# Issuing ScalarE's last expert-weight loads before the first two gathers of a mixture-of-experts layer instead of after them

## The chip, the cores and the metric

The program runs on 1 core of one Trainium2 chip. The core has TensorE (PE, matrix products), VectorE (DVE), ScalarE (ACT), GpSimd (POOL) and SyncE (SP), which run side by side and wait for each other only through semaphores, and 16 DMA engines that all queues share. The metric is the device time of one execution in microseconds (us): 2251.23 us, the median of 3 runs (2248.44 to 2254.84).

## The reference

256 tokens of width 1024 (plus 256 context tokens) pass through two blocks of two layers each. The first block has attention and a dense feed-forward part. Each layer of the second block has a mixer (attention beside a convolution, or beside pooling) and a mixture of experts; the change is in the latter. Cut to what matters:

```
def second_block(...):
    for i in range(2):
        x = x + g1 * mixer_i(...)                      # layer 0 also updates ctx
        hx = modulate(rmsnorm(x, ln2_g[i]), sh2, sc2)
        if i == 1:  x = x + g2 * moe(hx)               # 256 tokens
        else:       out = moe(concat(hc, hx)); ...     # 512 tokens: ctx and x

def moe(h):                                            # 32 experts in 4 groups of 8
    g_sel = argmax(h @ grp_w + grp_b)                  # one group for each token
    e_p, e_i = top_k(softmax(expert logits of that group), 2)
    wts = group probability * e_p / sum(e_p)
    # tokens sorted by expert; for each expert e:
    hid = silu(xb @ w_gate[e]) * (xb @ w_up[e])        # xb: the tokens of expert e
    y   = (hid @ w_down[e]) * wt                       # scattered back and added
```

Everything is float32. `w_gate[e]` and `w_up[e]` are 1024 x 512 and `w_down[e]` is 512 x 1024, 2 MB each, so one layer's experts are 32 x 6 MB of weights.

## The kernel before

**The ring.** Weights stream through a ring of 6 tiles in SBUF, 2 MB each. SyncE issues the loads (`load`, line 2317) in a fixed order; a load into a tile waits until TensorE has released that tile (`used`). A mixture-of-experts layer starts with gate and up of expert 0, then gate 1, up 1, down 0, gate 2: six tiles. The seventh load waits for the products of expert 0.

**Tiles outside the ring.** For experts 17 and 18 (`MID = 8`, line 56) and down of expert 16, four (layer 0) or five (layer 1) weight tiles are not loaded through the ring but by ScalarE into free memory outside it (`spare_pieces`, line 2188; `spare_load`, line 2304). `down_a` is one piece of 2 MB in the memory of the transposed tokens XT. `gate_b` has a piece of 1 MB in `modacc` and one of 1 MB in `xn`. In layer 0 `gate_a` has a piece of 1.5 MB and one of 0.5 MB (at column 7168, part of the memory that holds rows of tokens on their way out). The other pieces are loaded earlier, beside the projection before the layer.

**The start of the layer, in order.** TensorE makes the router's logits from XT (`pe_logits`, line 1474) and turns XT back into rows of tokens (`pe_token`, line 1508). ScalarE copies these rows out of PSUM and stores them in `tokens_d` in DRAM (`act_token`, line 1517; 512 KB a store, four in layer 0 and two in layer 1), which increments `token_stored`. VectorE picks the experts and makes the list of tokens (`dve_moe`, line 1763; `routed`). GpSimd waits for the stores and for `routed`, and then issues an indirect DMA for each expert that gathers its 64 rows (256 KB) from `tokens_d` into `Xg` (`pool_moe`, line 1964, `gather`, line 1970); the first two go out at once, each later one when TensorE has turned the rows in its buffer (`x_turned`). TensorE, after six products that only keep it busy (`pe_awake`, line 428, called at line 1608), waits for the first gather (`tokens_in`, line 1585), turns the rows (`turn_x`, line 1549), and multiplies by gate and up of expert 0 (`gate_up`, line 1558).

**ScalarE around the change** (`act_moe`, line 1673): the exponentials of the router, then a wait until both of the first gathers have landed (lines 1682 and 1683), then the last loads of tiles outside the ring (`down_a`, the second piece of `gate_b`, and in layer 0 the second piece of `gate_a`), then the experts. SyncE's queue, ScalarE's and GpSimd's are separate (q1, q10 and q0 in the profile) and are served by the same 16 DMA engines.

Of the kernel before, what the change touches and what calls it, by code (L numbers as in the profile page):

```python
# [196 lines left out]
def build(nc, ins, out):  # L197
    ctx = ExitStack()
    with ctx:
# [52 lines left out]
        def area(off, *shape):  # L252
            n = int(np.prod(shape))
            assert off + n <= ARENA, (off, n)
            a = arena[:, off:off + n]
            if len(shape) == 2:
                return a.rearrange("p (a b) -> p a b", a=shape[0])
            if len(shape) == 3:
                return a.rearrange("p (a b c) -> p a b c", a=shape[0], b=shape[1])
            return a  # L260
# [60 lines left out]
        def tile_used(eng, tile, i=0):  # L321
            eng.wait_ge(used[tile.slot], use(tile, i) + 1)
# [114 lines left out]
        def act_root_table(act):  # L437

            act.activation(small[:, 15:16], C("eps"), ACT.Sqrt)
# [1061 lines left out]
        def mid_used(eng, tile):  # L1501

            if tile.slot is None:
                eng.wait_ge(tile.done, tile.done_at)
            else:
                tile_used(eng, tile)
# [161 lines left out]
        def combine_order(tiles):  # L1668
            return range(tiles)

            return (2, 3, 0, 1)[4 - T:] if T == 4 else (0, 1)

        def act_moe(act, m, after=None):
            s, b0, T = m.s, m.b, m.tiles
            act.wait_ge(s.group_top, b0.group_top + 1)
            for t in range(T):
                act.activation(m.gexp[:, t, :], m.logits[:, t, 0:EG], ACT.Exp, bias=m.ngtop[:, t:t + 1],
                               accum_out=m.gsum[:, t:t + 1]).then_inc(s.group_exp, 1)
            act.wait_ge(s.expert_gap, b0.expert_gap + 1)
            act.activation(m.ratio, m.gap, ACT.Exp).then_inc(s.expert_exp, 1)  # L1680
            act.sem_inc(s.y_copied, 2)
            for u in range(2):
                act.wait_ge(s.gathered[u], b0.gathered0 + 16)
            spare_load(act, m, "down_a", 0)
            spare_load(act, m, "gate_b", 1)
            if m.l == 0:
                spare_load(act, m, "gate_a", 1)

            def x_out(u, done):
                act.copy(XgT[:, u, :], PS[:, 4 + u, :]).then_inc(done, 1)  # L1690

            def swish_gate(u, done):
                act.activation(swish[CAP:P, :], PS[0:CAP, u, :], ACT.Silu).then_inc(done, 1)  # L1693

            def y_out(u, done):
                act.copy(Yo[:, u, :], PS[:, 2 + u, :]).then_inc(done, 1)  # L1696

            def gate_out(u, gate, i=0):
                tile_used(act, gate, i)
                swish_gate(u, s.swish)  # L1700

            def rows_out(u, dn, i=0, first=False):
                tile_used(act, dn, i)
                if not first:
                    act.wait_ge(s.y_stored[u], b0.y_stored0 + i * 16)
                y_out(u, s.y_copied)

            W, last = m.T, NE // 2 - 1
            gate_out(0, W.head[0])
            gate_out(1, W.body[0])  # L1710
            rows_out(0, W.body[2], first=True)
            gate_out(0, W.body[3])
            rows_out(1, W.body[5], first=True)


            def both(i, B):
                gate_out(1, B[0], i)
                rows_out(0, B[2], i)
                gate_out(0, B[3], i)
                rows_out(1, B[5], i)  # L1720

            def middle(M):
                for u, gate, dn in ((1, M.gate_a, M.down_a), (0, M.gate_b, M.down_b)):
                    mid_used(act, gate)
                    swish_gate(u, s.swish)
                    mid_used(act, dn)
                    act.wait_ge(s.y_stored[1 - u], b0.y_stored0 + MID * 16)
                    y_out(1 - u, s.y_copied)

            with act.Fori(1, MID) as i:  # L1730
                both(i, W.body)
            middle(m.mid)
            with act.Fori(MID + 1, last) as i:
                both(i, W.rest)
            act.wait_ge(s.routed, b0.routed + 2)
            extra = act.value_load(m.regs[0:1, OVER:OVER + 1], min_val=0, max_val=m.over)
            gate_out(1, W.tail[0])
            for u in range(2):
                tile_used(act, W.tail[2 + u])
                act.wait_ge(s.y_stored[u], b0.y_stored0 + last * 16)  # L1740
                y_out(u, s.y_copied)
            o = m.o
            with act.If(extra > 0):
                with act.Fori(0, extra) as i:
                    act.wait_ge(o.step, i * STEPS + X_TURNED)
                    x_out(0, o.step)
                    act.wait_ge(o.step, i * STEPS + GATE_UP)
                    swish_gate(0, o.step)
                    act.wait_ge(o.down, i + 1)
                    act.wait_ge(s.y_stored[0], b0.y_stored0 + NE // 2 * 16)  # L1750
                    y_out(0, o.step)
                    act.wait_ge(o.y_stored, (i + 1) * 16)
            if T == 4:
                act_root_table(act)
            act.wait_ge(s.weights_ready, b0.weights_ready + 1)
            for n, t in enumerate(combine_order(T)):
                act.wait_ge(s.fetched[n], (b0.fetched0, b0.fetched2)[n // 2] + 16)
                act.activation(fetched[n][:, 0, :], fetched[n][:, 0, :], ACT.Copy, scale=m.wts[:, 0, t:t + 1])\
                   .then_inc(s.weighted, 1)
                if after:  # L1760
                    after(n)
# [421 lines left out]
        def eighths(off, n):  # L2183
# [6 lines left out]
                 down_a=[(area(0, 4, D), 0)],  # L2190
# [4 lines left out]
                 down_a=[(area(0, 4, D), 0)],  # L2195
# [97 lines left out]
        def expert(w, l, e, k):  # L2293

            return w[l, bass.ds(e, 1), :, :].rearrange("a (p k) n -> p (a k) n", k=k)

        def spare_source(part):

            name, half = part.split("_")
            return {"gate": ("ex_gate_2", KD, 2 * MID + 1 + (half == "b")),  # L2300
                    "up": ("ex_up_2", KD, 2 * MID + 1 + (half == "b")),
                    "down": ("ex_down_2", 4, 2 * MID + (half == "b"))}[name]

        def spare_load(eng, m, part, *which):

            tile = m.spare[part]
            name, k, e = spare_source(part)
            src = expert(ins[name], m.l, e, k)
            for n in which:
                piece, first = tile.pieces[n]  # L2310
                eng.dma_start(piece, src[:, first:first + piece.shape[1], :]).then_inc(tile.loaded, 16)
# [326 lines left out]
        def _(act):  # L2638
# [124 lines left out]
            def first_sum(n):  # L2763
                if n == 1:
                    act_norm_tile(act, L1.nx, 0)
            act_moe(act, moes[0], after=first_sum)
            norm_tile_out(act, L1.nx, 0, 0)
            act_norm_tile(act, L1.nx, 1)
# [28 lines left out]
            norm_tile_out(act, L1.nx2, 1, 0)  # L2797
            act_token(act, moes[1], 1)
            act_moe(act, moes[1])


# [307 lines left out]
```

## Time and profile before

| | |
|---|---|
| median of the runs | 2251.23 us (2248.44 to 2254.84) |
| span of the profiled execution, first to last instruction | 2239.2 us |
| its own time around the span | the page gives none; the median of the runs is 12.0 us above the span |
| TensorE busy | 2042.7 us (91%) |
| mean DMA rate over the span | 282 GB/s |
| q1 (SyncE's loads) | 575.10 MB, 65.3% of the 16 engines' time |
| q10 (ScalarE's loads and stores) | 22.21 MB, 2.6% |
| q0 (GpSimd's: gathers, scatters and others) | 33.31 MB, 6.0% |

The span is from the first to the last instruction of the execution that the profiler took. "Busy" is the time in which an engine had an instruction running, whether or not the program's end depended on it; the chain of waits tells which work the end depended on. The experts of layer 0 run from about 1066 to 1580 us of the span and those of layer 1 from about 1745 to 2220 us.

### The profile page before, as it was taken

What the parts mean: (1) busy time and instruction counts of PE and PEld (TensorE: products, weight loads), DVE (VectorE), ACT (ScalarE), POOL (GpSimd) and SP (SyncE); (2) the same over time, 40 slices, a digit from 0 to 9 for tenths busy, and PEclk for the clock granted to TensorE, in tenths of its full rate; (3) what the DMA queues carried; (4) which work ended last, traced back from release to release, by engine and by line L of the source; (5) the groups of instructions that cost most, each with busy time, mean ns of one, the idle gap of its engine ahead of it and who ended that gap; (6) DMA issues with size and microseconds to landing.
All of it is one profiled execution on the core that took longest, in us unless ns stands there. A gap on an engine that the chain in (4) does not pass through costs nothing.

```text
span 2239.2 us, 22554 instructions
## 1 busy us (share of the span) xinstructions
PE 2042.7 (91%) x8674; PEld 1065.9 (48%) x8674; DVE 850.8 (38%) x1698; ACT 401.1 (18%) x881; POOL 239.7 (11%) x303
## 2 busy tenths in 40 slices
PE   8989999999999999999988899889688998899885
PEld 3456666444766576446433334333355433334332
DVE  4756773564877127955211111010543211111111
ACT  2241000133000123653000000000342100000001
POOL 2000000000000003210111111111000111111110
PEclk9999999999999999999999999999899999999998
DMA  8865888452688612113999999999735899998996
GB/s 276 226 220 141 299 299 297 141 181 93 251 310 310 211 38 76 76 73 144 368 393 416 399 414 360 408 411 407 273 156 224 313 417 422 418 403 341 413 421 245
DMA packets 130829, 631.63 MB, mean 282 GB/s; under 512 B 16004, under 2 KB 18212, under 8 KB 104384
## 3 DMA queue, kind: packets, MB, share of 16 engines
q1 hardware_dynamic: 108064, 575.10, 65.3%
q0 software_dynamic: 19120, 33.31, 6.0%
q10 hardware_dynamic: 3568, 22.21, 2.6%
q8 instruction: 46, 0.75, 0.1%
q14 instruction: 31, 0.25, 0.0%
HBM read 625.46 MB, written 26.57 MB: 291 GB/s over the span
## 4 chain that ended last, share of the span: by engine, by line
PE 67%; DMA 25%; DVE 4%; ACT 2%; issue 1%; SPq 1%; ACTq 0%; POOL 0%; DVEq 0%; POOLq 0%
DMA ring<-ex_up 21%; PE PS L1563 15%; PE PS L1236 10%; PE PS L1225 9%; PE PS L685 6%; PE PS L1163 6%; PE PS L1581 4%; PE PS L588 3%; DMA ring<-a_w_qkv 2%; PE PS L2515 2%; PE PS L1553 1%; PE PS L1021 1%; PE PS L1201 1%; PE PS L2546 1%; PE PS L1037 1%
## 5 line engine op out<-in xcount | busy, mean ns | idle before, releaser
L1563 PE MATMUL PS<-ring,arena 128*64 128x512 f32 x976 | 476.1, 645 | 89.1 <-DMA ring<-ex_up 87.3
L1566 PE MATMUL PS<-ring,arena 128*64 128x512 f32 x992 | 483.9, 645 | 0.0
L1563 PEld LDWEIGHTS PS<-ring,arena 128*64 128x64 f32 x976 | 139.0, 148 | 361.5 <-issue 349.0
L1890 DVE COPY arena<-PS 128x512 f32<-128x512 f32 x64 | 44.3, 692 | 617.9 <-PE PS L1553 617.9
L1581 PE MATMUL PS<-ring,arena 128*64 128x512 f32 x1008 | 231.6, 601 | 1.5 <-DVE arena L1886 1.5
L1236 PE MATMUL PS<-ring,arena 128*128 128x512 f32 x512 | 222.6, 592 | 0.0
L1225 PE MATMUL PS<-arena,ring 128*128 128x256 f32 x896 | 196.9, 380 | 0.0
L1225 PEld LDWEIGHTS PS<-arena,ring 128*128 128x128 f32 x896 | 169.2, 190 | 32.6 <-issue 10.1
L1236 PEld LDWEIGHTS PS<-ring,arena 128*128 128x128 f32 x512 | 97.0, 190 | 115.1 <-issue 114.3
L1693 ACT ACTIVATE arena<-PS 64x512 f32<-64x512 f32 x65 | 38.3, 589 | 616.2 <-PE PS L1563 581.4
L1972 POOL DMA_INDIRECT arena<-tokens_d,arena x65 | 62.4, 960 | 736.1 <-PE PS L1553 553.1
L1566 PEld LDWEIGHTS PS<-ring,arena 128*64 128x64 f32 x992 | 141.0, 148 | 0.0
L1163 PE MATMUL PS<-ring,arena 128*128 128x512 f32 x288 | 128.0, 597 | 2.5 <-issue 1.7
L1581 PEld LDWEIGHTS PS<-ring,arena 128*64 128x64 f32 x1008 | 67.8, 137 | 115.6 <-issue 109.7
L1326 DVE SCALAR_TENSOR_TENSOR modacc<-ring,silu_c,modacc 128x512 f32<-128x512 f32 x168 | 112.8, 744 | 0.0
L1326 DVE SCALAR_TENSOR_TENSOR xn<-ring,silu_c,xn 128x512 f32<-128x512 f32 x168 | 112.7, 743 | 0.0
L1553 PEld LDWEIGHTS PS<-const,arena 64*128 64x128 f32 x585 | 84.9, 245 | 52.8 <-issue 52.8
L1886 DVE COPY arena<-PS 128x256 f32<-128x256 f32 x65 | 27.6, 424 | 196.2 <-PE PS L1572 196.2
L1978 POOL DMA_INDIRECT rows_d<-arena x65 | 65.6, 1009 | 263.9 <-ACT arena L1696 215.5
L1553 PE MATMUL PS<-const,arena 64*128 64x64 f32 x585 | 93.8, 303 | 0.0
L1696 ACT COPY arena<-PS 128x512 f32<-128x512 f32 x65 | 38.1, 587 | 288.2 <-PE PS L1581 284.0
L588 PE MATMUL PS<-ring,arena 128*128 128x512 f32 (+1 forms) x256 | 85.7, 491 | 3.3 <-DVE arena L2905 1.1
(317 smaller groups left out, 2238.5 us busy)
## 6 DMA issues: line engine op xcount, KB each, us to landing
ring<-ex_down SPq DMA_DIRECT2D x63, 2048.0 KB, 23.3
ring<-ex_up SPq DMA_DIRECT2D x62, 2048.0 KB, 22.6
ring<-ex_gate SPq DMA_DIRECT2D x61, 2048.0 KB, 17.4
ring<-ffn_w SPq DMA_DIRECT2D x32, 2048.0 KB, 13.0
ring<-mod_w SPq DMA_DIRECT2D x24, 2048.0 KB, 10.0
ring<-a_w_qkv SPq DMA_DIRECT2D x8, 2048.0 KB, 33.6
ring<-b_w_qkv SPq DMA_DIRECT2D x6, 2048.0 KB, 8.0
ring<-w_in_ab SPq DMA_DIRECT2D x3, 2048.0 KB, 7.8
```

Source lines behind the costliest of these rows:

```text
L588: mm = pe.matmul(PS[:, u % 4, 0:w.width], q.src[:, k, w.t * P:(w.t + 1) * P], w8(w.tile, w.width)[:, k, :], start=(k == 0), stop=(k == KD ...
L685: mm = pe.matmul(PS[:, bank, :], x[:, k, :], w[:, k, :], start=(k == 0), stop=(k == 3))
L1163: mm = pe.matmul(PS[:, x.bank(u), :], x.src(k)[:, w.t * P:(w.t + 1) * P], rhs, start=(i == 0), stop=(i == len(w.terms) - 1))
L1225: mm = pe.matmul(PS[:, b, (c % 2) * 2 * P:(c % 2 + 1) * 2 * P], w8(tile)[:, k, c * P:(c + 1) * P], XL[:, k, :], start=(k == 0), stop=(k == ...
L1236: mm = pe.matmul(PS[:, 4 + 2 * t + h, :], hiddenT[:, half, c, t * P:(t + 1) * P], w4(tile)[:, c, h * BANK:(h + 1) * BANK], start=first and ...
L1326: ins = dve.scalar_tensor_tensor(acc, w, silu_c[:, k, v:v + 1], acc, ALU.mult, ALU.add)
L1553: mm = pe.matmul(PS[:, 4 + u, k * CAP:(k + 1) * CAP], Xg[0:CAP, u, :].rearrange("p (m k) -> p k m", k=KD)[:, k, :], ident[0:CAP, 0:CAP], s ...
L1563: g = pe.matmul(PS[0:CAP, u, :], xT[:, k, :], gate[k], start=(k == 0), stop=(k == KD - 1))
L1566: h = pe.matmul(PS[CAP:P, u, :], xT[:, k, :], up[k], start=(k == 0), stop=(k == KD - 1))
L1581: mm = pe.matmul(PS[h * CAP:(h + 1) * CAP, 2 + u, :], hidT[:, k, :], rows_of_tile(tile)[:, k, h * BANK:(h + 1) * BANK], start=(k == 0), st ...
L1972: pool.indirect_dma_start(out=Xg[0:CAP, u, :], out_offset=None, in_=tokens_d, in_offset=bass.IndirectOffsetOnAxis(ap=m.idx[0:CAP, blk:blk ...
L1978: pool.indirect_dma_start(out=half_rows, out_offset=bass.IndirectOffsetOnAxis(ap=m.row[:, blk:blk + 1], axis=0), in_=Yo[:, u, :], in_offse ...
```

## The change

The load of `down_a` is moved ahead of the exponentials and waits for the logits alone. The other one or two loads stay behind the exponentials, but wait for the stores of the tokens and no longer for the first two gathers. No load is added or dropped, and no other engine's instructions move.

```
@@ act_moe @@
             s, b0, T = m.s, m.b, m.tiles
+            act.wait_ge(s.logits, b0.logits + T)
+            spare_load(act, m, "down_a", 0)
             act.wait_ge(s.group_top, b0.group_top + 1)
             for t in range(T):
                 act.activation(m.gexp[:, t, :], ...
...
             act.sem_inc(s.y_copied, 2)
             for u in range(2):
-                act.wait_ge(s.gathered[u], b0.gathered0 + 16)
-            spare_load(act, m, "down_a", 0)
+                act.wait_ge(s.token_stored[u], b0.token_stored0 + 16 * (T // 2))
             spare_load(act, m, "gate_b", 1)
             if m.l == 0:
                 spare_load(act, m, "gate_a", 1)
```

ScalarE's instructions at the start of layer 0's experts before; `arena<-ex_down` is `down_a`, `xn<-ex_gate` the second piece of `gate_b`, `arena<-ex_gate` that of `gate_a`, L1677 and L1680 are the exponentials and L1693 the first expert's.

```order
396 L1523 DMA tokens_d<-arena 128x1024 [waits moe_token_copied]
397 L1677 ACT_TABLE_LOAD
398 L1677 ACTIVATE arena<-arena 128x4 [waits moe_group_top]
399 L1677 ACTIVATE arena<-arena 128x4 x3
400 L1680 ACTIVATE arena<-arena 128x4 [waits moe_expert_gap]
401 L2311 DMA arena<-ex_down 128x4096 [waits moe_gathered1,moe_gathered0]
402 L2311 DMA xn<-ex_gate 128x2048
403 L2311 DMA arena<-ex_gate 128x1024
404 L1693 ACT_TABLE_LOAD
```

The same place on ScalarE with the change (lines below the edit are one or two further down).

```order
396 L1523 DMA tokens_d<-arena 128x1024 [waits moe_token_copied]
397 L2312 DMA arena<-ex_down 128x4096 [waits moe_logits]
398 L1679 ACT_TABLE_LOAD
399 L1679 ACTIVATE arena<-arena 128x4 [waits moe_group_top]
400 L1679 ACTIVATE arena<-arena 128x4 x3
401 L1682 ACTIVATE arena<-arena 128x4 [waits moe_expert_gap]
402 L2312 DMA xn<-ex_gate 128x2048 [waits moe_token_stored1,moe_token_stored0]
403 L2312 DMA arena<-ex_gate 128x1024
404 L1694 ACT_TABLE_LOAD
```

`down_a` moved from behind the exponentials and the wait for the gathers to the place right behind the last store of tokens; the other two keep their place and change what they wait for. Layer 1 has the same start with two stores and without the last load; with the change it reads:

```order
550 L1523 DMA tokens_d<-xn 128x1024 [waits moe_token_copied]
551 L2312 DMA arena<-ex_down 128x4096 [waits moe_logits]
552 L1679 ACT_TABLE_LOAD
553 L1679 ACTIVATE arena<-arena 128x4 [waits moe_group_top]
554 L1679 ACTIVATE arena<-arena 128x4
555 L1682 ACTIVATE arena<-arena 128x2 [waits moe_expert_gap]
556 L2312 DMA xn<-ex_gate 128x2048 [waits moe_token_stored1,moe_token_stored0]
557 L1694 ACT_TABLE_LOAD
```

Here too `down_a` stands directly behind the last store, ahead of the exponentials.

## Rows read from the trace of the kernel before

**Rows 1.** The page's chain of waits that ended last, by line
```profile
DMA ring<-ex_up 21%; PE PS L1563 15%; PE PS L1236 10%; PE PS L1225 9%; PE PS L685 6%; PE PS L1163 6%; PE PS L1581 4%; PE PS L588 3%; DMA ring<-a_w_qkv 2%; PE PS L2515 2%; PE PS L1553 1%; PE PS L1021 1%; PE PS L1201 1%; PE PS L2546 1%; PE PS L1037 1%
```

**Rows 2.** Busy time by stretch, layer 0; last columns: granted clock, DMA share, GB/s
```profile
1057.60:1060.00 2.40, 0.45 (x6) 0.34 (x6) 1.96 (x6) 2.39 (x9) 0.00 (x0) 1.00 0.69 275
1060.00:1066.60 6.60, 6.60 (x40) 3.75 (x39) 1.04 (x4) 0.21 (x3) 1.98 (x2) 0.74 0.10 27
1066.60:1077.00 10.40, 9.62 (x41) 3.38 (x40) 7.09 (x29) 1.28 (x1) 0.93 (x1) 0.84 0.91 341
...
1088.00:1320.00 232.00, 202.47 (x906) 86.78 (x908) 27.16 (x45) 17.58 (x30) 34.24 (x37) 0.93 1.01 405
```

**Rows 3.** Timeline of SyncE, layer 0: start us, us, what it issues
```profile
1042.84 0.33 SPq L2323 DMA_DIRECT2D ring<-ex_gate  x1
1077.02 0.33 SPq L2323 DMA_DIRECT2D ring<-ex_up  x1
```

**Rows 4.** Timeline of ScalarE's queue, layer 0: last store, first and last load
```profile
1057.24 0.33 ACTq L1523 DMA_DIRECT2D tokens_d<-arena  x1
...
1066.61 0.34 ACTq L2311 DMA_DIRECT2D arena<-ex_down  x1
...
1067.46 0.46 ACTq L2311 DMA_DIRECT2D arena<-ex_gate  x1
```

**Rows 5.** One line's DMAs: ScalarE's second and third load, layer 0, issue to landing
```profile
DMA to landing us min/median/max: 10.4/10.7/11.1
```

**Rows 6.** Chain of waits, start of layer 0's experts: start us, us, what
```profile
1066.06 1.38 PE PS L1553 x9
...
1068.21 0.94 PE PS L1563
...
1072.28 0.42 PE PS L1563
...
1077.00 1.39 PE PS L1553 x9
```

**Rows 7.** Timeline of GpSimd, layer 0: first and third gather
```profile
1062.18 1.01 POOL L1972 DMA_INDIRECT arena<-tokens_d,arena  x1 [82.39 <-issue]
...
1068.20 0.93 POOL L1972 DMA_INDIRECT arena<-tokens_d,arena  x1 [3.73 <-PE PS L1553]
```

**Rows 8.** The gathers' line in the stretch of layer 0's first gather
```profile
DMA to landing us min/median/max: 2.7/2.7/2.7
```

**Rows 9.** The same in the stretch of layer 0's third gather
```profile
DMA to landing us min/median/max: 7.1/7.1/7.1
```

**Rows 10.** The same over the whole span, 65 gathers
```profile
DMA to landing us min/median/max: 2.7/8.4/13.4
```

**Rows 11.** Busy time by stretch, layer 0, columns as in rows 2: the clock
```profile
1065.00:1068.60 3.60, 2.82 (x14) 1.69 (x14) 1.10 (x5) 0.65 (x1) 0.40 (x1) 0.97 0.52 112
1068.60:1071.60 3.00, 3.00 (x10) 0.82 (x8) 2.62 (x15) 0.63 (x1) 0.53 (x1) 0.50 0.96 404
```

**Rows 12.** Busy time by stretch, layer 1, columns as in rows 2
```profile
1737.00:1745.20 8.20, 6.78 (x26) 3.64 (x26) 2.21 (x9) 0.22 (x3) 1.95 (x2) 0.58 0.07 17
1745.20:1755.00 9.80, 9.02 (x39) 3.55 (x41) 6.34 (x29) 1.28 (x1) 0.94 (x1) 0.83 0.87 326
1755.00:1757.50 2.50, 2.32 (x15) 1.37 (x11) 0.15 (x1) 0.59 (x1) 0.00 (x0) 1.00 0.42 92
```

**Rows 13.** Timeline of ScalarE's queue, layer 1: last store and first load
```profile
1734.77 0.33 ACTq L1523 DMA_DIRECT2D tokens_d<-xn  x1
...
1745.24 0.34 ACTq L2311 DMA_DIRECT2D arena<-ex_down  x1
```

**Rows 14.** Timeline of GpSimd, layer 1: first gather
```profile
1740.99 0.98 POOL L1972 DMA_INDIRECT arena<-tokens_d,arena  x1 [52.73 <-DVE arena L1827]
```

**Rows 15.** The gathers' line in the stretch of layer 1's third gather
```profile
DMA to landing us min/median/max: 8.2/8.2/8.2
```

**Rows 16.** Chain of waits, start of layer 1's experts
```profile
1745.00 1.39 PE PS L1553 x9
```

More of the change, by code:

```diff
@@ L1674, in act_moe @@
             s, b0, T = m.s, m.b, m.tiles
+            act.wait_ge(s.logits, b0.logits + T)
+            spare_load(act, m, "down_a", 0)
             act.wait_ge(s.group_top, b0.group_top + 1)
@@ L1682, in act_moe @@
             for u in range(2):
-                act.wait_ge(s.gathered[u], b0.gathered0 + 16)
-            spare_load(act, m, "down_a", 0)
+                act.wait_ge(s.token_stored[u], b0.token_stored0 + 16 * (T // 2))
             spare_load(act, m, "gate_b", 1)
```

## The prediction, made before the changed kernel was run

> **What bounds the kernel now.** I read the chain of waits first. Its costliest line is the ring's load of an expert's up weights, 21% of the span [rows 1]: in the expert stretches the end hangs on the weight stream. So what counts is when the stream can start and how many bytes go through it. The busy times by stretch of layer 0 show both: from 1088 to 1320 us the 16 DMA engines are full (share 1.01, 405 GB/s), while from 1060 to 1066.6 they are nearly idle (share 0.10) [rows 2]. That idle stretch is the place into which the change moves loads, and at first sight a gift.
>
> SyncE's timeline says why they are idle. The last ring load ahead of the experts goes out at 1042.84 and the next one at 1077.02 [rows 3]. In between all six tiles are full, and SyncE waits for TensorE to finish the gate and up products of expert 0, which it does at 1077.00 [rows 6]. So the stream's start is not set by DMA but by TensorE: first gather landed, rows turned from 1066.06, first weight product at 1068.21, last one done at 1077.00 [rows 6]. The loads that the change moves run in just this gap: issued from 1066.61 [rows 4], they fill the engines from 1066.6 to 1077 (341 GB/s) [rows 2], when the stream could not use them. Layer 1 repeats it: idle from 1737 to 1745.2 (17 GB/s), loads from 1745.2 to 1755 (326 GB/s), and then a stretch of 92 GB/s in which the loads are through and the ring is not yet freed [rows 12].
>
> **The change part by part.** *ScalarE's own work.* No instruction is added; one issue of 0.34 us [rows 4] goes ahead of the exponentials. Their results are first read by VectorE behind the products of expert 0, after 1077.00 [rows 6], so this costs nothing; if that cover were gone it would cost its 0.34 us, once in a layer. Nothing that waits stands behind the new wait for the stores but expert 0's activation, needed after 1077.00 as well.
>
> *Where the loads go.* In layer 0 the last store is issued at 1057.24 and takes 0.33 us [rows 4], so `down_a` goes out at about 1057.6. The stores ahead of it keep the engines busy for 0.69 x 2.4 = 1.7 us [rows 2], to 1059.3. Then come 2097 + 1049 + 524 = 3670 kB (2, 1 and 0.5 MB). Before, the last of them landed at 1067.46 + 11.1 = 1078.6 [rows 4, 5], 12.0 us after the first issue. Counted from 1059.3 the last lands by about 1071. In layer 1 `down_a` goes out behind the last store, at 1735.1 and no longer at 1745.24 [rows 13]; the engines are free from 1737 [rows 12], and 3146 kB follow, 7.8 us at 405 GB/s [rows 2]: to about 1745, and landed by about 1747. GpSimd's first gather goes out at 1062.18 in layer 0 and 1740.99 in layer 1 [rows 7, 14], in both cases into the middle of these loads. Its issue time itself should not move: the stores' bytes are ahead of `down_a` on the same queue, and through by 1059.3, 2.9 us before the gather.
>
> *The first gather, layer 0.* Alone it takes 2.7 us [rows 8], lands at 1064.9, and TensorE picks it up at 1066.06 behind its keep-awake products: a slack of 1.2 us. What it takes beside such loads is shown by the third gather, issued at 1068.20 [rows 7] into the very same loads: 7.1 us [rows 9]. The median of all 65, mostly beside the stream, is 8.4, the longest 13.4 [rows 10]. I take 7.1, the same loads in the same queue: landing at 1069.3, and TensorE starts 3.2 us later. From below, 2.7 us would cost 0; from above the end of the loads at 1071 caps it, 4.9 us.
>
> *Layer 1.* The third gather, beside the same loads as those moved, takes 8.2 us [rows 15]; that would be 1749.2, but the loads are through by about 1747, so I take a landing near 1746.8, against a start at 1745.00 [rows 16]: 1.8 us later. Ends: 0 and 4.2.
>
> *TensorE's clock.* Before, the granted clock is 0.97 of full speed from 1065 to 1068.6, then 0.50 (1.2 GHz) to 1071.6 [rows 11], so that the first products take 0.94 instead of 0.42 [rows 6]. It fell after a stretch in which TensorE was busy 2.82 of 3.6 us and rose after one of unbroken work. With the gather late, TensorE stands idle for 3 us ahead of turning the rows, and turns them at the low clock: 1.38 us [rows 6] becomes up to 2.8. I take 0.7 us in layer 0, where the turning begins at 1069.3 wholly past the fall, and 0.3 in layer 1. The products afterwards I leave as slow as they are (some five slow ones). Bounds for these in one layer: all fast, about 5 x 0.4 = 2 less; all 16 slow, about 11 x 0.42 = 4.6 more.
>
> *What the loads free.* Of layer 0's 3670 kB and the third gather's 262, 341 x 10.4 = 3546 kB are through by 1077 [rows 2]; 386 kB, 0.95 us at 405 GB/s, are in front of the stream. Without them the stream gains at most that; I take half, 0.5, because a new start has its own delay. In layer 1, 326 x 9.8 = 3195 kB [rows 12] is more than the loads, so nothing is gained.
>
> *The sum.* 3.2 + 1.8 + 0.7 + 0.3 - 0.5 = 5.5 us. All of it is ahead of the stream's start, and what follows is bound by the stream or by TensorE behind it, so it goes through to the end. The profiled execution's span is 2239.2 us and would become 2244.7. It has no time of its own beside the span; the median of the runs is 12.0 us above it, so 2251.2 + 5.5 = **2256.7 us**, 0.24% more.
>
> **A rule weighed against the row.** The third gather took 4.4 us more beside the loads than the first one alone [rows 8, 9]. The Trainium skill (DMA: Bandwidth & Descriptors, "Queues, rings and completion order") says that each DMA engine takes turns between the queues it has work for, a packet from each. By that rule a 256 KB gather would lose little more than half the rate, and the rival "no delay" below is what it would give. Its page also advises to issue a DMA early and wait for it late ("Rules for kernel authors"), which is what the change does; no run here yet shows that this pays where the engines have a gap anyway.
>
> **The rivals.** *Slower, by the clock (2266 us).* The idle time behind the keep-awake products leaves TensorE at 1.2 GHz for all 16 products of expert 0 in both layers: 2 x 4.6 = 9.2 us on top of the 5.5, so 2266. For it: the clock fell within 3 us after the busy stretch [rows 11]. Against it: before, it came back after 3.0 us of unbroken work, and expert 0 has 9 us of that. It decides from the point at which the clock comes back later than the fifth product. In one layer alone it gives 2261.
>
> *No delay (2250.7 us).* The gather takes turns with the loads: 262 kB at half of 405 GB/s are 1.3 us instead of 0.65, so it lands 0.65 us later, within the slack of 1.2, and only the 0.5 us is left as a gain. For it: the loads are on another queue. Against it: 7.1 and 8.2 us beside these very loads [rows 9, 15].
>
> *Faster, by the bytes (2234.4 us).* If the moved 3670 + 3146 = 6816 kB were taken out of the full stretch, 16.8 us at 405 GB/s would go. For it: that stretch is bound by DMA [rows 1, 2]. Against it: the loads lie in the gap ahead of it [rows 3, 12].
>
> That the change does not issue the loads earlier is hardly possible: the logits are long done when the last store goes out, and the stores' bytes are through at 1059.3 [rows 2].
>
> **How the numbers follow.** The forecast has 0.64, the clock 0.15, no delay 0.17, the bytes 0.04. A difference of 0.3%, 6.8 us, is about what a measurement of this kernel tells from no change, so slower begins at 2258.0. The forecast's own range is 2253 to 2261 (gather terms of 1 to 4.9 and 0 to 4.2, the clock's small terms); about a quarter of it, 0.17, is above 2258. Slower: 0.15 + 0.17 = 0.32; within 0.3%: 0.47 + 0.17 = 0.64; faster: 0.04. The range takes in no delay and the clock's case in one layer with some room: 2250 to 2264.
>
> **What would show it.** Right: `down_a` issued at about 10 us ahead of the first turned rows; the first gather of layer 0 taking about 7 us, that of layer 1 about 6; an idle wait of TensorE for the gathers of 3.2 and 1.8 us between the keep-awake products and the turned rows; and then an engine gap of DMA up to the ring's next load, which comes 4 and 2 us later than before. A first gather of under 3.5 us makes the forecast wrong and no delay right; a granted clock of 0.50 through all of expert 0 makes it the clock's rival; a first wait for the up weights that comes earlier in the span than before, counted from the start of the experts, would speak for the bytes.

## The result, and the profile after

The changed kernel takes 2254.78 us, the median of 16 runs (2250.07 to 2267.16), against 2249.43 us before (16 runs, 2239.86 to 2255.12). The ratio is 1.0034, with a 95% interval of 1.0022 to 1.0047: 7.6 us slower (5 to 10.6). The two medians are 5.4 us apart; executions of one kernel differ by up to 17 us, so the size is known no better than the interval says. Forecast were 5.5 us more and a time of 2256.7 us. Each ratio further down is to the kernel before in runs made beside it.

The chain of waits at the start of layer 0's experts, of the kernel after (start us, us, what), with the same stretch as [rows 6]. In front of the turned rows (L1553) there now stands the gather:

```profile
1066.06 1.93 PE PS L1541 x19
...
1069.30 6.42 DMA arena<-tokens_d,arena
...
1075.76 1.51 PE PS L1553 x9
...
1078.04 1.12 PE PS L1563
...
1087.54 1.39 PE PS L1553 x9
```

And at the start of layer 1's, where [rows 16] stood:

```profile
1752.11 7.12 DMA arena<-tokens_d,arena
...
1759.28 1.50 PE PS L1553 x9
...
1761.55 1.12 PE PS L1563
...
1770.64 1.38 PE PS L1553 x9
```

In the chain of the kernel before, the products that keep TensorE busy (L431) stood in front of the turned rows of layer 0:

```profile
1061.59 4.47 PE PS L431 x6
```

Alone the first gather took 2.7 us [rows 8] and was not in the chain; now it takes 6.4 and 7.1 us and is. TensorE's own rows say how long it stood idle for it (in brackets; start us, us, instruction):

```profile
1075.76 1.49 PE L1553 MATMUL PS<-const,arena 64*128 64x64 f32 x9 [1.99 <-DMA arena<-tokens_d,arena]
```

```profile
1759.28 1.49 PE L1553 MATMUL PS<-const,arena 64*128 64x64 f32 x9 [3.16 <-DMA arena<-tokens_d,arena]
```

The busy times by stretch of layer 0 of the kernel after (last columns: granted clock, DMA share, GB/s) show where the loads went and what they left behind; they answer to [rows 2, 11]:

```profile
1064.30:1069.30 5.00, 3.24 (x33) 3.17 (x33) 2.67 (x8) 2.26 (x9) 0.00 (x1) 0.50 0.95 351
1069.30:1075.70 6.40, 4.47 (x6) 1.62 (x6) 0.25 (x1) 0.00 (x0) 1.98 (x2) 0.73 0.78 305
1075.70:1087.50 11.80, 10.95 (x42) 4.08 (x42) 7.10 (x29) 0.00 (x0) 0.94 (x1) 0.71 0.02 6
```

The stretch in front of the gather is full now, and the one behind it, while TensorE works on expert 0, is empty: 6 GB/s. SyncE's next ring load waits for TensorE as before [rows 3]:

```profile
1048.44 0.33 SPq L2324 DMA_DIRECT2D ring<-ex_gate  x1
1087.57 0.33 SPq L2324 DMA_DIRECT2D ring<-ex_up  x1
```

**Where the 12 us between the two profiled spans (2239.2 and 2251.2) come from.** I cut each span at VectorE's clearing of the gather buffer (its first instruction of a layer's experts), at SyncE's first ring load behind it (the stream's start), and at the last down product of the layer. "Stage" below is from the clearing to the stream's start.

| us | before | after | difference |
|---|---|---|---|
| start to the clearing in layer 0 | 1049.7 | 1055.2 | +5.6 |
| stage of layer 0 | 27.36 | 32.32 | +4.96 |
| stream of layer 0 | 502.1 | 502.6 | +0.5 |
| to the clearing in layer 1 | 152.0 | 152.1 | +0.1 |
| stage of layer 1 | 24.86 | 28.44 | +3.58 |
| stream of layer 1 | 462.5 | 459.9 | -2.6 |
| to the end | 20.75 | 20.62 | -0.1 |

The first 5.6 us lie a millisecond ahead of the change, and kernels with the loads left out or moved elsewhere have values from 1050 to 1058 there: these are differences of executions, and the profiled one of before is a short one. So one span against another says little here. The stages do.

### The profile page after: what moved, and what is told of

Its sections match the earlier page's. It is cut to its first block, busy times and chain, and to the rows that moved or that the text cites. A ratio compares the mean times of both kernels' runs of the same rounds, so it can differ in the third digit from the quotient of the medians.

```text
span 2251.2 us, 22554 instructions
## 1 busy us (share of the span) xinstructions
PE 2050.9 (91%) x8674; PEld 1070.7 (48%) x8674; DVE 851.6 (38%) x1698; ACT 401.4 (18%) x881; POOL 239.4 (11%) x303
## 4 chain that ended last, share of the span: by engine, by line
PE 67%; DMA 25%; DVE 4%; ACT 2%; issue 2%; SPq 1%; ACTq 0%; POOLq 0%; DVEq 0%
DMA ring<-ex_up 21%; PE PS L1563 15%; PE PS L1236 10%; PE PS L1225 9%; PE PS L685 6%; PE PS L1163 6%; PE PS L1581 4%; PE PS L588 3%; PE PS L2516 2%; DMA ring<-a_w_qkv 2%; PE PS L1553 1%; PE PS L1021 1%; PE PS L1037 1%; PE PS L1201 1%; PE PS L1008 1%
## 5 line engine op out<-in xcount | busy, mean ns | idle before, releaser
L1553 PEld LDWEIGHTS PS<-const,arena 64*128 64x128 f32 x585 | 84.9, 245 | 58.1 <-issue 51.1
L1553 PE MATMUL PS<-const,arena 64*128 64x64 f32 x585 | 93.9, 304 | 5.2 <-DMA arena<-tokens_d,arena 5.2
## 6 DMA issues: line engine op xcount, KB each, us to landing
ring<-ffn_w SPq DMA_DIRECT2D x32, 2048.0 KB, 12.8
```

Of the source, the lines that this page charges most:

```text
L1553: mm = pe.matmul(PS[:, 4 + u, k * CAP:(k + 1) * CAP], Xg[0:CAP, u, :].rearrange("p (m k) -> p k m", k=KD)[:, k, :], ident[0:CAP, 0:CAP], s ...
```

## The experiments

All have the cut of the table above. "Gather" is the time of the first gather from issue to landing; "out" is when it is issued, counted from the clearing. "Stream" is from the stream's start to the last down product.

| kernel | gather, layer 0 / 1 | out | stage | stream | ratio to before, 95% |
|---|---|---|---|---|---|
| before | 2.7 / 2.8 | 12.5 / 9.9 | 27.4 / 24.9 | 502.1 / 462.5 | |
| after | 6.4 / 7.1 | 14.1 / 9.9 | 32.3 / 28.4 | 502.6 / 459.9 | 1.0034 [1.0022, 1.0047] |
| e1_down | 3.0 / 4.1 | 13.7 / 10.5 | 29.5 / 26.1 | 504.3 / 466.3 | 1.0027 [1.0008, 1.0047] |
| e1_again | 2.7 / 4.3 | 14.1 / 10.5 | 27.8 / 25.9 | 502.8 / 463.6 | 1.0014 [0.9999, 1.0030] |
| e2_gates | 4.3 / 3.0 | 12.5 / 9.9 | 27.8 / 24.9 | 501.8 / 463.0 | 1.0018 [0.9996, 1.0040] |
| e3_half | 2.8 / 3.8 | 13.6 / 9.9 | 29.5 / 24.9 | 502.6 / 463.1 | 0.9992 [0.9975, 1.0010] |
| e4_none | 2.9 / 2.9 | 13.9 / 9.9 | 29.5 / 24.9 | 502.3 / 463.1 | 1.0002 [0.9987, 1.0016] |
| e5_late | 2.9 / 2.9 | 14.1 / 10.5 | 29.5 / 25.7 | 508.2 / 470.3 | 1.0052 [1.0034, 1.0069] |
| e6_awake | 5.8 / 5.6 | 14.1 / 10.5 | 29.5 / 25.7 | 501.5 / 462.1 | 1.0010 [0.9991, 1.0028] |
| e7_more | 7.5 / 2.8 | 14.2 / 10.5 | 32.9 / 25.7 | 501.2 / 462.3 | 1.0031 [1.0013, 1.0049] |
| e8_after | 6.0 / 7.1 | 14.0 / 10.5 | 32.1 / 29.4 | 506.5 / 462.7 | 1.0028 [1.0009, 1.0047] |

One thing must be read off before the others: "out" differs between executions whatever the loads do. It is 12.5 or 13.6 to 14.2 in layer 0 and 9.9 or 10.5 in layer 1 (e4_none, without any early load, has 13.9 and 9.9). That goes with TensorE's clock during the routing. The stretch of the eight products of line 1533, in the kernel before and then in the kernel after (third number from the end: the granted clock):

```profile
1056.98:1057.80 0.82, 0.82 (x9) 0.70 (x7) 0.08 (x1) 0.43 (x2) 0.00 (x0) 1.00 1.03 420
```

```profile
1062.58:1064.13 1.55, 1.53 (x8) 1.40 (x7) 0.08 (x1) 1.46 (x2) 0.00 (x0) 0.50 1.03 354
```

They took 0.82 us at 2.4 GHz and 1.55 at 1.2 GHz. So a stage may be compared only with one of the same "out". For layer 0 that is 29.5 (e3_half, e4_none, e5_late), and not the 27.4 of before. Even this is not enough by itself: e1_again has an "out" of 14.1 and a stage of 27.8, because there the clock stays at 1.00 through the products of expert 0 as well, in the same kernel as e1_down:

```profile
1070.65:1077.80 7.15, 7.12 (x33) 2.31 (x33) 6.38 (x28) 0.00 (x1) 0.94 (x1) 1.00 0.46 190
```

**e1_down: only `down_a` early.** The diff against before:

```
+            act.wait_ge(s.logits, b0.logits + T)
+            spare_load(act, m, "down_a", 0)
             act.wait_ge(s.group_top, b0.group_top + 1)
...
                 act.wait_ge(s.gathered[u], b0.gathered0 + 16)
-            spare_load(act, m, "down_a", 0)
             spare_load(act, m, "gate_b", 1)
```

> Only the load of down_a goes out early (behind the last token store); the other one or two pieces wait for the first two gathers, as before. The stage counted is from VectorE's clearing of the gather buffer to the end of expert 0's products: 27.3 us in layer 0 and 24.8 in layer 1 before, 32.3 and 28.4 with the whole change. Theory 'bytes still in front': a gather is late by what is left of the loads when it goes out. down_a alone (2097 kB, 5.2 us at 405 GB/s) is through some 2 us after the gather goes out in layer 0 and 1 us after it in layer 1, so the gather takes 4 to 5 us instead of 2.7, within or just past the slack of 1.2 us: stage longer by 0 to 1 us in layer 0, 0 in layer 1, ratio to before 1.000 to 1.001. Rival 'any load on the engines costs the gather its 4 us': both stages as long as with the whole change, ratio 1.003. Rival 'each load costs in proportion to its bytes': about 60% of the change, ratio 1.002.

Measured: the gathers take 3.0 and 4.1 us (4 to 5 were expected), and the stages are 29.5 and 26.1, that is 0 and 0.4 us more than without early loads at the same "out". So the stages do as the first theory has it, and by the stages the two rivals fall: 2 MB in front of the gather cost it almost nothing. But the ratio of 1.0027 is more than the theory has and lies where the rivals put it, so the kernel was run again (e1_again, below).

**e2_gates: only the pieces of the gate weights early.** The diff against before:

```
             for u in range(2):
-                act.wait_ge(s.gathered[u], b0.gathered0 + 16)
-            spare_load(act, m, "down_a", 0)
+                act.wait_ge(s.token_stored[u], b0.token_stored0 + 16 * (T // 2))
             spare_load(act, m, "gate_b", 1)
             if m.l == 0:
                 spare_load(act, m, "gate_a", 1)
+            for u in range(2):
+                act.wait_ge(s.gathered[u], b0.gathered0 + 16)
+            spare_load(act, m, "down_a", 0)
```

> Only the pieces of the gate weights go out early (they wait for the token stores), down_a waits for the first two gathers, and goes out last. Theory 'bytes still in front': 1573 kB in layer 0 are issued some 1.5 us ahead of the gather and need 3.9 us, 1049 kB in layer 1 some 2.5 us ahead and need 2.6; the gather takes 4 to 5.5 us in layer 0 (stage longer by 0 to 1.5 us) and about 3 in layer 1 (0). Ratio to before 1.000 to 1.001. Rival 'any load costs the gather its 4 us': 1.003 as with the whole change. Rival 'in proportion to the bytes': about 40% of the change, 1.0014.

Measured: 4.3 us in layer 0, of which the slack takes most (stage 27.8 against 27.4 at the same "out"), and 3.0 in layer 1 (no difference). As the first theory has it. The interval of the ratio holds both 1.000 and the 1.0018 of its middle, so the total does not decide. Taken together with e1_down: each part alone costs the stages at most 0.4 us in a layer, both together 2.8 and 3.6. What counts is whether loads are still running when the gather is.

**e3_half: half of `down_a` early.** The diff against the changed kernel (the other half, and the gate pieces, wait for the gathers; the count that experts 17 and 18 wait for is higher by one load):

```
-            spare_load(act, m, "down_a", 0)
+            src = expert(ins["ex_down_2"], m.l, 2 * MID, 4)
+            act.dma_start(m.spare["down_a"].rows[:, 0:2, :], src[:, 0:2, :]).then_inc(s.spare_loaded, 16)
...
-                act.wait_ge(s.token_stored[u], b0.token_stored0 + 16 * (T // 2))
+                act.wait_ge(s.gathered[u], b0.gathered0 + 16)
+            src = expert(ins["ex_down_2"], m.l, 2 * MID, 4)
+            act.dma_start(m.spare["down_a"].rows[:, 2:4, :], src[:, 2:4, :]).then_inc(s.spare_loaded, 16)
...
```

> Half of down_a (1049 kB) goes out early, behind the last token store; its other half and the pieces of the gate weights wait for the first two gathers. Theory 'bytes still in front': 2.6 us of transfer behind the stores are through by the time the first gather goes out, so it takes 2.7 to 3.5 us, the stages are as long as before (27.3 and 24.8 us), and what was left of the loads at the start of the weight stream (about 1 us in layer 0) is gone: ratio to before 0.9995 to 1.000. Rival 'any load costs the gather its 4 us': ratio 1.003.

Measured: as the theory has it, 2.8 and 3.8 us and stages as without early loads. The ratio of 0.9992 cannot be told from 1; this is the version that might have beaten both kernels, and what it could gain is below what these runs can tell.

**e4_none: without the moved loads.** The lines of the three loads and their wait are gone, and the count that experts 17 and 18 wait for is lower by as much.

```
-            for u in range(2):
-                act.wait_ge(s.gathered[u], b0.gathered0 + 16)
-            spare_load(act, m, "down_a", 0)
-            spare_load(act, m, "gate_b", 1)
-            if m.l == 0:
-                spare_load(act, m, "gate_a", 1)
...
-                              spare_loaded=16 * sum(len(pieces) for pieces in spare_pieces[l].values()))
+                              spare_loaded=16 * (sum(len(pieces) for pieces in spare_pieces[l].values()) - 3 + l))
```

> The loads that the change moves are left out altogether (three in layer 0, two in layer 1, 6.8 MB), so experts 16 to 18 compute with whatever is in these tiles. Theory 'the loads lay in a gap': before, they cost only what was left of them at the start of the weight stream, about 1 us in layer 0: 0 to 1 us faster, ratio 0.9995 to 1.000, stages as before. Rival 'the bytes count wherever they lie': 6816 kB at 405 GB/s, 16.8 us faster, ratio 0.9925.

Measured: 1.0002 [0.9987, 1.0016]. The 6.8 MB were free before, to within the 3 us that the interval leaves. "The bytes count wherever they lie", which would have been 0.9925, is ruled out, and with it the gain that the change could have been made for.

**e5_late: the loads behind the stream's start.** The diff against before, beside the removal of the wait and the loads as in e4_none (the count stays):

```
             gate_out(0, W.head[0])
+            spare_load(act, m, "down_a", 0)
+            spare_load(act, m, "gate_b", 1)
+            if m.l == 0:
+                spare_load(act, m, "gate_a", 1)
```

> The loads that the change moves go out late instead: behind ScalarE's activation of expert 0, when the weight stream has started. Theory 'the gap is what makes them free': the first gathers are as before (2.7 us) and the stages 27.3 and 24.8 us, but 6816 kB now stand in the full stretch: 16.8 us at 405 GB/s, less the 1 us that was left of them there before, so 13 to 17 us slower, ratio 1.006 to 1.0075. Rival 'it does not matter where the bytes lie as long as the gathers are not held up': 1.000.

Measured: 1.0052 [1.0034, 1.0069], some 12 us, a little under the 13 to 17 expected, with gathers and stages as without early loads. The streams are longer by 5.9 us in layer 0 and 7.2 in layer 1 than in e4_none, together 13.1. So the same bytes cost 12 to 13 us in the full stretch, nothing that these runs can tell in the gap behind the gather, and 6 to 8 in front of it.

**e6_awake: the change, with more products that keep TensorE busy.** The diff against the changed kernel:

```
-            pe_awake(pe, 6, 3)
+            pe_awake(pe, 6, 5)
```

> The whole change, with ten instead of six of the products that keep TensorE busy ahead of expert 0, so that it idles 0.3 to 1.5 us before the first gather lands instead of 2.0 and 3.1. Theory 'the cost is the late gather, the clock adds little': the gathers still take 6.4 and 7.1 us, and only the 0.1 us of the turned rows and 0.7 and 0.3 us of the products come back: ratio to before 1.0025 to 1.0035, as the change alone (1.0034). Rival 'the clock': with no long idle stretch the granted clock stays high, the 16 products of expert 0 take 7 to 8 us instead of 9.5 and 9.1, and 3 to 4 us come back in all: ratio 1.0015 to 1.002.

Measured: 1.0010, and stages of 29.5 and 25.7 us, just those of the kernels without early loads, though the gathers still take 5.8 and 5.6 us. By these rows my theory was wrong and the rival right; the total alone could not say so, since its interval (0.9991 to 1.0028) reaches into the ranges of both. The chain of this kernel in layer 0 shows it:

```profile
1070.38 6.15 PE PS L431 x10
1076.53 1.39 PE PS L1553 x9
...
1078.69 0.64 PE PS L1563
...
1079.34 0.42 PE PS L1563
```

The rows are turned 1.7 us later than in e4_none, but the products of expert 0 then run at 0.42 us from the second on. Busy times by stretch (columns as above), first of e6_awake, then of the kernel after and of e4_none; the last row of each is expert 0's products:

```profile
1070.30:1076.20 5.90, 5.90 (x11) 2.46 (x10) 0.25 (x1) 0.00 (x0) 1.98 (x2) 0.71 0.79 311
1076.20:1078.70 2.50, 1.72 (x12) 1.32 (x11) 0.76 (x3) 0.00 (x0) 0.03 (x1) 1.00 0.00 0
1078.70:1085.80 7.10, 7.10 (x33) 2.29 (x33) 6.34 (x27) 0.00 (x0) 0.91 (x1) 1.00 0.04 9
```

```profile
1075.70:1078.00 2.30, 1.49 (x9) 1.31 (x9) 0.71 (x3) 0.00 (x0) 0.00 (x0) 0.59 0.00 0
1078.00:1087.50 9.50, 9.46 (x33) 2.78 (x33) 6.40 (x28) 0.00 (x0) 0.94 (x1) 0.74 0.02 7
```

```profile
1069.10:1071.30 2.20, 1.49 (x10) 1.30 (x9) 0.68 (x3) 0.00 (x0) 0.00 (x0) 1.00 0.00 0
1071.30:1080.10 8.80, 8.73 (x33) 2.63 (x33) 6.42 (x29) 0.00 (x0) 0.94 (x1) 0.81 0.03 7
```

The same products take 7.1 us at a granted clock of 1.00 (2.4 GHz), 8.8 at 0.81 and 9.5 at 0.74. With ten keep-awake products the clock stays at 2.4 GHz through all of expert 0 (7.1 us in layer 1 as well), and that pays for the late gather. It does not remove the late gather: layer 0 of e1_again has the same high clock and a gather in time, and its stage is 27.8, that is 1.7 us shorter. And in layer 1, where this stage is 3.7 us under that of e8_after at the same "out", 1.3 of these come from rows turned sooner, since the gather took 5.6 us and not 7.1. Ten keep-awake products without early loads were not run, so what they would give the kernel before is open.

**e1_again: e1_down once more**, without a change.

> The same kernel as in the run with only down_a early, again. There the ratio was 1.0027 [1.0008, 1.0047], though its stages (29.5 and 26.1 us) were those of the kernels without any early load (29.5 in the one without the loads, 25.7 in the one with late loads at the same position of the routing) but for 0.4 us. Theory 'bytes still in front, its cost 0.4 us': ratio 1.000 to 1.001, the first one came from what the attention and the routing take in different executions. Rival 'there is a cost of some 5 us outside the stages': again 1.002 to 1.004, and the stretch from the stream's start to the last down product is again 2 to 4 us longer than 502.3 and 463.1.

Measured: 1.0014 [0.9999, 1.0030], stages of 27.8 (at the high clock, as shown above) and 25.9 us, streams of 502.8 and 463.6. The longer streams of the first run (504.3 and 466.3) did not come back, so they were that execution's. Whether `down_a` alone costs 0.4 us or some 3 cannot be settled from these totals; the rival of 5 us outside the stages has no support left in the profile.

**e7_more: more loads in front of the gather, layer 0 alone.** The diff against the changed kernel: in layer 0 three more pieces, which otherwise run beside the projection, follow `down_a`; layer 1 is as before.

```
+            if m.l == 0:
+                spare_load(act, m, "down_a", 0)
+                spare_load(act, m, "gate_a", 0)
+                spare_load(act, m, "gate_b", 0)
+                spare_load(act, m, "up_b", 0)
...
-            spare_load(act, moes[0], "gate_a", 0)
-            spare_load(act, moes[0], "gate_b", 0)
-            spare_load(act, moes[0], "up_b", 0)
```

> The change in layer 0 alone (layer 1 as before), and there three more loads go out early behind down_a: the first pieces of gate_a, gate_b and up_b (3.7 MB), which otherwise run beside the projection. 5.8 MB, 14 us at 405 GB/s, then stand in front of the first gather of layer 0. Theory 'the gather shares the engines with the loads': it takes 7 to 9 us whatever stands in front, as beside the stream (median 8.4), the stage of layer 0 is 32.5 to 35 us and that of layer 1 25 to 26. Rival 'the gather gets its turn when the loads in front are through': it lands some 24 to 26 us after VectorE's clearing, that is 10 to 12 us after it went out, and the stage takes 36 to 39 us. Ratio: about 1.001 to 1.002 by the theory, 1.003 to 1.0045 by the rival.

Measured: the gather of layer 0 takes 7.5 us, from 1069.53 in the chain. Ahead of it went out not 5.8 but 7.3 MB: the second pieces of the gate weights, 1.6 MB, follow 3 us before the gather, as in the changed kernel, and the expectation had left them out.

```profile
1069.53 7.52 DMA arena<-tokens_d,arena
...
1077.09 1.51 PE PS L1553 x9
```

The DMA view of 1050 to 1090 us has GpSimd's queue (packets, MB, share; three gathers) and the last of these loads (KB, us to landing):

```profile
q0 software_dynamic: 240, 0.25, 2.2%
...
arena<-ex_gate ACTq DMA_DIRECT2D x1, 512.0 KB, 18.7
```

This load was issued at 1066.65 and landed 18.7 us later, at 1085.4, 8 us after the gather. So the rival is ruled out, and the stage is 32.9 us, not its 36 to 39: the gather shares the engines with the loads and does not wait for their end. It took 7.5 us here, and the third gathers of the kernel before, beside 3 to 4 MB, 7.1 and 8.2 [rows 9, 15]; where the loads end sooner it takes less. The ratio of 1.0031 [1.0013, 1.0049] does not decide: its middle lies in the rival's range, and the 1.0015 that 3.4 us in one layer would give lies inside its interval.

**e8_after: the changed kernel beside these two.**

> The changed kernel itself, beside the two others on one chip. If its cost is the late gather and the products of expert 0 behind it, about 6 us (2.8 in layer 0 and 3.6 in layer 1 by the stages), the ratio is 1.002 to 1.0035 and above that of the run with down_a alone; if the cost were of another kind that down_a alone has as well, both would be equal.

Measured: 1.0028, 6.3 us, with 6.0 and 7.1 us for the gathers and stages of 32.1 and 29.4: 2.6 us more than e4_none in layer 0, and 3.7 more than e5_late in layer 1, both at the same "out". The ratios of e1_again and of this kernel are ordered as expected, though their intervals overlap.

Two things stay open. In e1_down, e2_gates and e7_more the middle of the total is 3.6 to 5.7 us above what the stages say, and in e1_down the interval does not reach down to it; e3_half and e4_none show no such excess. For the whole change the excess is 1.2 us in the first runs and none in e8_after. A further cost of early loads outside the stages is not excluded. And the stream of layer 0 took 506.5 us in e8_after, some 4 more than in most kernels. Of these, 2.7 are expert 1, which took 13.8 us instead of 11.1 at a granted clock of 0.75; where the rest comes from is not known.

## Why the prediction was right, step by step

**The gap.** Right. SyncE's stream starts when TensorE has done expert 0's products, before and after, and the moved loads had lain in the gap before that: left out, they give back nothing (e4_none); put behind it, they cost 13 us (e5_late).

**The stores and ScalarE's own work.** Right in effect. In the kernel after, `down_a` follows the last store within 0.4 us. The store took 3.5 us to landing, where the stores of layer 0 had taken 2.6 to 2.9, and landed at 1065.28, just ahead of the two loads that wait for it:

```profile
1061.78 0.33 ACTq L1523 DMA_DIRECT2D tokens_d<-arena  x1
1062.15 0.48 ACTq L2312 DMA_DIRECT2D arena<-ex_down  x1
...
1065.32 0.34 ACTq L2312 DMA_DIRECT2D xn<-ex_gate  x1
1065.68 0.56 ACTq L2312 DMA_DIRECT2D arena<-ex_gate  x1
```

In layer 1 the store landed at 1749.29, half a microsecond behind the last exponential, and the second load waited for it. The gather's issue did not move with it: the stores had landed 4.0 and 2.8 us before the gathers went out, and "out" in layer 1 is 9.9 in both.

**The first gathers.** Right in kind, but the sum is right by luck, since two misses cancel. Forecast were 3.2 us in layer 0 and 1.8 in layer 1; TensorE stood idle for 1.99 and 3.16. Against kernels of the same "out", the rows are turned 2.1 us later in layer 0 (20.5 against 18.45, counted from the clearing; 1.6 in e8_after) and 3.2 in layer 1 (17.06 against 13.82; 3.0 in e8_after). In layer 0 the gather took 6.4 and not 7.1, since the loads ended with it (the last landed at 1075.98); and the slack was 1.6 us and not 1.2, because at that "out" the keep-awake products end later. In layer 1 I let it land at 5.8 us, when the loads would be through; the loads were through about a microsecond later than I had worked out, and the gather took 7.1. The estimate that a gather takes some 7 us, or until the loads end if that comes first, was sound; e7_more shows its first half and e1_down its second.

**The clock.** Forecast was 1.0 us in both layers together, from the turned rows. The turned rows lost 0.1 us each, but the products lost 0.7 (9.5 us against 8.8) and 0.3 (9.1 against 8.8), in e8_after 1.0 and 0.7. So the sum of 1.2 came from another place than I had put it, and its nearness is luck as well: the step "the products afterwards I leave as slow as they are" was off by 1.0 us. The rival of all products at 1.2 GHz did not occur (the clock granted over them was 0.74 in layer 0); the opposite bound, all at 2.4 GHz, did in e6_awake, and was worth 1.7 us in a layer.

**What the loads free.** Forecast was a gain of 0.5 us; the stream of layer 0 takes 502.6 us after and 502.1 to 502.3 before and without the loads. There is no gain (e8_after has 506.5). The 386 kB that I took for the rest of the loads held 262 kB for a gather, which moves far less (see the rule below). That of layer 1 is 2.6 us shorter in this one profile and not in e8_after (462.7), so I do not count it.

**The sum.** 5.5 us were forecast. The stages of the same "out" give 2.8 + 3.6 = 6.4 us, and the runs 7.6 (5 to 10.6) and 6.3 (2 to 10.6) in the repetition. The 12.0 us between the profiled span of before and the median are not time around the span: in the runs listed with their spans a time is only 1.9 us above its span (2256.57 and 2254.7 in e1_down), so the profiled execution of before is one of the shortest. They did not enter the difference. The time itself, 2256.7, was 1.9 us too high mainly because the median of before, 2251.23 in 3 runs, is 2249.43 in 16.

**The rule weighed.** The gather beside the loads costs 3 to 5 us more than alone, and the rival that I had worked out from taking turns (0.65 us) fell. It counted 262 kB for a gather, which is the size of the buffer. What moves is less: 0.25 MB for the three gathers in the view of e7_more, and 27 GB/s x 6.6 us = 178 kB in all in the stretch of [rows 2] in which the first two ran. So the gather's own bytes explain even less of the delay than 0.65 us; what does is not shown by these runs. That the gather lands while the loads go on (e7_more) agrees with the rule of the Trainium skill (DMA: Bandwidth & Descriptors, "Queues, rings and completion order") that each DMA engine takes turns between the queues it has work for; the price beside bulk loads is what the runs add. The advice of the Trainium skill to issue a DMA early (DMA: Bandwidth & Descriptors, "Rules for kernel authors") did not pay here, since the time ahead of the gather was the dearer half of the gap.

## What to carry to other kernels

A stretch in which the DMA engines are idle is free for bulk loads only if nothing small that others wait for runs in it: here loads of 3.7 and 3.1 MB in front of a gather of at most 256 KB made 6 to 7 us of 2.7, and the same loads behind it cost nothing that could be measured. Before moving a load, find what the stream that follows waits for; where that is an engine and not the DMA, moving bytes ahead of it gained nothing here. Where executions differ by more than the effect, compare a stage between two events with one that began in the same state and ran at the same clock, and not span with span.

## What the runs showed of the hardware that I had not expected

The same routing, without any load beside it, took 12.5 us up to the gather in one execution and 13.9 and 14.1 in others, by the granted clock at that moment. Expert 1 in layer 0, from the stream's start to SyncE's next load of gate weights, took 11.1 us at a granted clock of 1.00 (before), 12.8 at 0.87 (e2_gates) and 13.8 at 0.75 (e8_after). The 12.8 cost nothing in the end: the streams of e2_gates, e6_awake and e7_more are 501.2 to 501.8 us long, against 502.1 before. And four more keep-awake products, 1.7 us of work that computes nothing, more than paid for themselves beside the early loads: the stages were 29.5 and 25.7 us with ten of them and 32.1 and 29.4 with six (e8_after, the same "out"). They ran in time in which TensorE would else have waited for the gather.
